# Four of sixteen gate chunks computed with the input projection by seven block products; fewer fill products afterwards

### What does this kernel compute?

```
proj = xm @ lp['w_in']
(qkv_a, gate_a, a_a, b_a, q_b, k_b, v_b, u_c, v_c, q_d, k_d, v_d, mgate) = jnp.split(proj, split_points(), axis=-1)
o_a = gdn_mixer(short conv of qkv_a, then a recurrence over chunks, forward and backward)
o_b = diff_attention(...)      # 4 heads with two softmaxes each
o_c = sgu_mixer(u_c, v_c, ...)
o_d = attend(...)              # 4 query heads, 2 key heads
br = jnp.stack([o_a, o_b, o_c, o_d], axis=2)
up = jnp.einsum('btnw,nwd->btnd', br, lp['w_branch'])
gt = jax.nn.sigmoid(mgate.reshape(B, T, N_BRANCH, D_MODEL))
merged = jnp.sum(gt * up, axis=2)
h = h + g1 * (merged @ lp['w_out'])
```

### What does the change do?

Per layer, four of the sixteen gate chunks become chunks 9 to 12 of the projection, made like its feature chunks: 28 products of 128x256 (seven block products of four) and 16 of 128x128 for the context tokens. Their results go to a buffer of two slots and from there to `gate_rows`. The fill products fall from 512 to 384 per layer, and so do the fixed counts. The block of the projection ends after the last of the four stores. The constants, the weights of the short convolution and two small vectors are loaded in the block of the projection instead of at the start of the recurrence or at the end of the experts' block. In the first layer, half of the first tile's turned columns are copied by VectorE instead of ScalarE, as the second layer had it already.

```
+        convw, dtb, alog = sm(700, CONV, NQKV), sm(580, 8), sm(588, 8)
+        GW, GM = 256, 4
         chunks = tok_chunks[:1] + [(0, 256), (256, 256), (512, 256)] + tok_chunks[1:]
-        is_feat = [at < QKV_COLS for at, _ in chunks]
+        FIRST_GATE = len(chunks)
+        chunks += [(GATE_COL + c * GW, GW) for c in range(GM)]
+        is_feat = [at < QKV_COLS or at >= GATE_COL for at, _ in chunks]
+        gate_out = ar(OALL, 2, 2, T)
...
-        GCHUNKS = 4 * D // GW
+        GCHUNKS = 4 * D // GW - GM
...
+            sp.dma_start(consts[:, P:CONST_WORDS], a["consts"][:, P:]).then_inc(S["consts_in"], 16)
+            for k in range(CONV):
+                sp.dma_start(convw[:, k, :], a["gdn_conv"][ds(layer, 1), k, :].rearrange("a (c p) -> p (a c)", p=P),
+                             allow_slow_non_contiguous=True).then_inc(S["conv_in"], 16)
...
+            def store_gates(n):
+                sp.wait_ge(S["pr_v"], (PRODUCTS - 1) * units_before[n + 1])
+                sp.wait_ge(S["cx_done"], base_c[n] + 2)
+                c = n - FIRST_GATE
+                sp.dma_start(gate_rows[2 * c:2 * c + 2].rearrange("f p t -> p f t"), gate_out[:, n % 2, :, :])\
+                  .then_inc(S[f"gst{n % 2}"], 16)
+
+            for n in range(FIRST_GATE, len(chunks) - 1):
+                store_gates(n)
             sp.wait_ge(S["pr_ps"], product_at(len(chunks) - 1, 4, 0))
             load_gate_weights(sp, S["gate_w"], 0, layer)
+            store_gates(len(chunks) - 1)
+            for j in range(2):
+                sp.wait_ge(S[f"gst{j}"], 16 * (GM // 2))
...
-                copy_turned(act, own, PN, 0)
+                copy_turned(act, own, PN, 0, range(KD // 2))
...
+                copy_turned_half(v, own, PN)
...
-            FILL_PRE = 22 * KD + 15
-            FILL_K, FILL_KK, FILL_X, FILL_T, FILL_U, FILL_S, FILL_Y = 2, 3, 3, 1, 1, 2, 2
+            FILL_PRE = 18 * KD + 7
+            FILL_K, FILL_KK, FILL_X, FILL_T, FILL_U, FILL_S, FILL_Y = 2, 2, 2, 1, 1, 1, 1
...
-                    fill(10 * KD + 6)
+                    fill(7 * KD + 6)
...
                         if t in (1, 3):
-                            fill(KD)
+                            fill(KD // 2)
...
                     ins.then_inc(G["g16_ps"], 1)
-                    fill(2 * KD)
+                    fill(KD + 4)
...
-                        fill(2 * KD if d == 0 else KD + 4)
+                        fill(KD + 4)
                     pe.wait_ge(G["x16"], 2 * (BW - 1))
...
-            item_fill = [0 if i >= NI else 3 if att_items[i][0] == 0 else 4 for i in range(NI + 1)]
+            item_fill = [0 if i >= NI else 1 if att_items[i][0] == 0 else 2 for i in range(NI + 1)]
...
-                        ahead = 2 if i and i + 1 < NI and not scored_with[i + 1] else 0
+                        ahead = min(2, item_fill[i]) if i and i + 1 < NI and not scored_with[i + 1] else 0
```

More of the change, by code:

```diff
@@ L309, in build @@
         N_NAMES = ("h_out gate_w w0 w1 w2 own_a own_v std xm nt_ps nt_done proj_ps evac_a evac_v aw rows_in mod_ps "
-                   "row_done stored_mod cx_ps cx_done pr_ps pr_a pr_v tsum ")
-        X_NAMES = "st0 st1 xt_ps xt_done h_ps sig hdn ht_ps ht_done y_ps y_v g2 fused y_half nt_v "
-        PN = sems("first", N_NAMES + "ctx_in lat_in ident_in consts_in cond_loaded sig cond_ready aw0 aw1 aw2 aw3 rows0_in mod0_ps row0_done "
+                   "row_done stored_mod cx_ps cx_done pr_ps pr_a pr_v tsum gst0 gst1 nt_v conv_in consts_in ")
+        X_NAMES = "st0 st1 xt_ps xt_done h_ps sig hdn ht_ps ht_done y_ps y_v g2 fused y_half "
+        PN = sems("first", N_NAMES + "ctx_in lat_in ident_in cond_loaded sig cond_ready aw0 aw1 aw2 aw3 rows0_in mod0_ps row0_done "
                            "cols_ps cols")
@@ L316, in build @@
         XF = sems("last", X_NAMES + "gain own_a own_v std done out")
-        G = sems("gdn", "conv_in tiny_in own_a own_v own_p conv sig silu sq ssq sqrt qkn tr_ps tr_done ab_abs "
+        G = sems("gdn", "own_a own_v own_p conv sig silu sq ssq sqrt qkn tr_ps tr_done ab_abs "
                         "ab_exp la gcol_ps gcols gexps g_ps kk_ps kq_ps gsub dt bt mm bs t_ps t_done u_ps x_new xt_half xt_new "
@@ L360, in result_blocks @@
             at, half = chunks[n][0], chunks[n][1] // 2
+            if n >= FIRST_GATE:
+                return [gate_out[:, n % 2, c, CTX + r * HALF:CTX + (r + 1) * HALF] for r in range(2) for c in range(2)]
             if is_feat[n]:
@@ L368, in context_result @@
             at, w = chunks[n]
+            if n >= FIRST_GATE:
+                return gate_out[:, n % 2, c, 0:CTX], psum[:, 3, 0:CTX]
             if is_feat[n]:
@@ L377, in product_out @@
             return psum[:, 4 + product_at(n, i, p) % 4, 0:HALF if is_feat[n] else chunks[n][1] // 2]
-        GW = 256
         HT = T // 2
-        GCHUNKS = 4 * D // GW
+        GCHUNKS = 4 * D // GW - GM
         PER_CHUNK = 2 * (GW // P)
@@ L388, in load_gate_weights @@
         def load_gate_weights(sp, sem, chunk, layer):
-            at = GATE_COL + chunk * GW
+            at = GATE_COL + (GM + chunk) * GW
             sp.dma_start(gw[chunk % 2], a["w_in"][ds(layer, 1), :, at:at + GW].rearrange("a (k p) n -> p (a k) n", p=P))\
@@ L420, in load_later_chunks @@
                     load_ada_half(sp, layer, 2 + m // 2, m % 2, slotN, S["aw"])
+            sp.dma_start(consts[:, P:CONST_WORDS], a["consts"][:, P:]).then_inc(S["consts_in"], 16)
+            for k in range(CONV):
+                sp.dma_start(convw[:, k, :], a["gdn_conv"][ds(layer, 1), k, :].rearrange("a (c p) -> p (a c)", p=P),
+                             allow_slow_non_contiguous=True).then_inc(S["conv_in"], 16)
+            for dst, src in ((dtb, a["gdn_dt_bias"][ds(layer, 1)].rearrange("a d h -> (a d h)")),
+                             (alog, a["gdn_a_log"][ds(layer, 1)].rearrange("a d h -> (a d h)"))):
+                sp.dma_start(dst, src.partition_broadcast(P)).then_inc(S["conv_in"], 16)
             sp.wait_ge(S["xm"], NT)
@@ L425, in load_later_chunks @@
             store_ada(sp, layer, 2, 3, rowsN, S["stored_mod"])
+            def store_gates(n):
[6 more added lines that the diff above has]
+                store_gates(n)
             sp.wait_ge(S["pr_ps"], product_at(len(chunks) - 1, 4, 0))
             load_gate_weights(sp, S["gate_w"], 0, layer)
+            store_gates(len(chunks) - 1)
+            for j in range(2):
+                sp.wait_ge(S[f"gst{j}"], 16 * (GM // 2))
+            sp.wait_ge(S["conv_in"], 16 * (CONV + 2))
+            sp.wait_ge(S["consts_in"], 16)
+            sp.wait_ge(S["stored_mod"], 16 * 2)
             sp.wait_ge(S["gate_w"], 32)
-            sp.wait_ge(S["stored_mod"], 16 * 2)
         def evacuate(t, copy):
@@ L451, in project @@
                 for k in range(k0, k1):
-                    if t == 0 and e and k == KD // 2:
+                    if t == 0 and k == KD // 2:
                         pe.wait_ge(S["nt_v"], 1)
@@ L548, in copy_even @@
                 c0, units = base_c[n], range(units_in[n])
+                if n == FIRST_GATE:
+                    act.wait_ge(S["mod_ps"], 6)
+                if n >= FIRST_GATE + 2:
+                    act.wait_ge(S[f"gst{n % 2}"], 16 * ((n - FIRST_GATE) // 2))
                 def first_products():
@@ L664, in _ @@
                 load_later_chunks(sp, PN, 0)
-                sp.wait_ge(PN["consts_in"], 16)
             @block.tensor
@@ L688, in _ @@
                 tile_std(own, PN, 0, junkP)
-                act.wait_ge(awP[3], 16)
-                act.dma_start(consts[:, P:CONST_WORDS], a["consts"][:, P:]).then_inc(PN["consts_in"], 16)
                 act.wait_ge(PN["cols"], 2)
-                copy_turned(act, own, PN, 0)
+                copy_turned(act, own, PN, 0, range(KD // 2))
                 act.wait_ge(PN["lat_in"], 16)
@@ L718, in _ @@
                 copy_cols(own, 6, PN["cols"])
+                own.settle(PN["cols"])
+                copy_turned_half(v, own, PN)
                 for t in range(1, NT):
@@ L735, in move_gates @@
                 half = (part % 2) * HT
-                sp.dma_start(gate_rows[c * (GW // P) + part // 2, :, half:half + HT], gout[:, i % 3, :])\
+                sp.dma_start(gate_rows[(GM + c) * (GW // P) + part // 2, :, half:half + HT], gout[:, i % 3, :])\
                   .then_inc(W[f"gs{i % 3}"], 16)
@@ L806, in build @@
             sig = ar(TMP, 2, CONV_OUT)
-            convw = ar(TMP + 1300, CONV, NQKV)
             oq = ar(TMP + 1300 + 32, 2, 256)
@@ L817, in build @@
             ekd = sm(500, NT, 16)
-            dtb, alog = sm(580, 8), sm(588, 8)
             def pos(t):
@@ L873, in _ @@
                     clear(sp, "gathers")
[L874 to L879, removed]
                     move_gates(sp, l, range((FILL_PRE + FILL_STEP) // KD))
@@ L1100, in _ @@
                         own.tell(nc.scalar.activation(sig[:, c % 2, :], qkv[:, c, :], ACT.Sigmoid), G["sig"])
-                        evac(c + 4)
```

(13 more changed lines are left out.)

### Where does the old version spend its time?

How to read it: one execution, slowest core, us unless ns; L and a number is a source line. 1 busy time by engine, 2 the same in 40 slices (tenths; PEclk the granted TensorE clock), 3 DMA queues, 4 the chain that set the end, 5 groups by cost and what they waited for, 6 DMA issues and landing times. The chain is left out here.

```text
span 2352.1 us, 34072 instructions
## 1 busy us (share of the span) xinstructions
PE 2185.1 (93%) x13440; PEld 1423.3 (61%) x13440; DVE 1025.8 (44%) x1970; ACT 557.0 (24%) x1166; POOL 589.3 (25%) x588
## 2 busy tenths in 40 slices
PE   5999999999999997899979999999999999969993
PEld 2788677776676754333348976777767766533331
DVE  1333656545554436122243337555645543442224
ACT  3100231123444411111130013121144443111111
POOL 0000202325000711666310001033420035046651
PEclk8999999999999999899989999999999999979997
DMA  9440221113111953988865122121221158079854
GB/s 356 173 177 19 65 67 63 51 42 123 46 46 57 329 206 150 389 329 340 295 226 203 48 57 84 59 72 51 76 81 38 36 207 282 37 297 355 314 212 172
DMA packets 191502, 366.20 MB, mean 156 GB/s; under 512 B 54816, under 2 KB 134368, under 8 KB 177520
## 3 DMA queue, kind: packets, MB, share of 16 engines
q1 hardware_dynamic: 137648, 205.05, 25.3%
q0 software_dynamic: 39168, 134.29, 15.1%
q10 hardware_dynamic: 14528, 24.69, 3.1%
HBM read 431.46 MB, written 54.10 MB: 206 GB/s over the span
## 5 line engine op out<-in xcount | busy, mean ns | idle before, releaser
L758 PE MATMUL psum<-arena,h 128*128 128x320 f32 x2048 | 618.7, 444 | 14.2 <-ACT h L776 8.5
L758 PEld LDWEIGHTS psum<-arena,h 128*128 128x128 f32 x2048 | 369.2, 191 | 156.6 <-issue 15.9
L2158 PE MATMUL psum<-arena 128*64 128x512 f32 x1152 | 262.7, 610 | 9.4 <-DMA arena<-in_moe_w,wrow 6.5
L1859 POOL DMA_INDIRECT arena<-in_moe_w,wrow x144 | 163.0, 1132 | 231.8 <-DVE wrow L2403 188.4
L2158 PEld LDWEIGHTS psum<-arena 128*64 128x64 f32 x1152 | 82.0, 140 | 165.1 <-issue 161.1
L471 PE MATMUL psum<-arena 128*128 128x207 f32 (+2 forms) x880 | 169.8, 349 | 0.0
L471 PEld LDWEIGHTS psum<-arena 128*128 128x128 f32 x880 | 156.3, 190 | 10.2 <-issue 5.0
L603 DVE TENSOR_TENSOR arena<-psum,arena 128x207 f32<-128x207 f32 (+2 forms) x154 | 59.7, 387 | 202.2 <-PE psum L471 201.4
L2035 PE MATMUL psum<-arena 128*128 128x512 f32 x320 | 141.2, 595 | 0.0
L2024 PE MATMUL psum<-arena 128*128 128x320 f32 x512 | 138.8, 433 | 1.9 <-ACT arena L2205 1.9
L2181 PE MATMUL psum<-arena 128*64 128x512 f32 x576 | 131.4, 598 | 0.9 <-ACT arena L2263 0.9
(11 more groups left out here) (360 smaller groups left out, 3118.9 us busy)
## 6 DMA issues: line engine op xcount, KB each, us to landing
arena<-in_ada_w SPq DMA_DIRECT2D x24, 2048.0 KB, 10.6
h<-in_w_in SPq DMA_DIRECT2D x32, 1024.0 KB, 5.4
gate_rows<-h SPq DMA_DIRECT2D x128, 160.0 KB, 1.8
arena<-gate_rows SPq DMA_DIRECT2D x16, 1280.0 KB, 12.1
y_rows<-arena ACTq DMA_DIRECT2D x72, 256.0 KB, 6.5
arena<-in_w_in SPq DMA_DIRECT2D x8, 1656.0 KB, 6.5
arena<-in_w_out SPq DMA_DIRECT2D x4, 2048.0 KB, 18.4
arena<-in_w_in SPq DMA_DIRECT2D x6, 1024.0 KB, 12.9
```

Source lines behind the costliest of these rows:

```text
L758: ins = nc.tensor.matmul(psum[:, gate_bank(i), 0:HT], gw[c % 2][:, k, f:f + P], gate_xt[:, k, half:half + HT], start=(k == 0), stop=(k == ...
L1859: nc.gpsimd.indirect_dma_start(out=wup[u % NS][:, i * 2048:(i + 1) * 2048], out_offset=None, in_=rows, in_offset=bass.IndirectOffsetOnAxis ...
L2158: ins = nc.tensor.matmul(psum[hf * HS:(hf + 1) * HS, 2 + j % 2, :], xgT[:, j % 2, c0:c0 + HS], w13[:, :, k, :], start=(k == 0), stop=(k == ...
```

### What were the times without the change?

| what | value |
|---|---|
| time, median of 3 runs | 2351.68 us |
| time of the profiled execution | 2354.35 us |
| span of the profiled execution | 2352.1 us |
| TensorE busy | 2185.1 us, 93% of the span |
| VectorE busy | 1025.8 us, 44% |
| ScalarE busy | 557.0 us, 24% |
| GpSimd busy | 589.3 us, 25% |
| mean granted TensorE clock | 0.972 |
| fill products (L758), both layers | 618.7 us in 2048 matmul instructions |
| one 160 KB gate store, issue to landing (median) | 1.8 us |

### Did it help?

Slower: a run takes 2.8% more time than it did.

The changed kernel took 2416.77 us (median of 4 runs, 2410.22 to 2421.49), the kernel before 2351.02 us in the same comparison: a ratio of 1.0276, 95% interval 1.0262 to 1.0291. It is slower by 66 us; 2384 us had been forecast, 33 us more than before.

What follows compares the result with a forecast made beforehand. TensorE, busy 93% of the span, was taken to bound the kernel where the change acts. The sum was 2352 - 22 (its work) + 57 (new idle time) - 3 (split copy, earlier loads) = 2384 us, range 2354 to 2402.

Steps and rivals of the forecast that it cites:

- The direction: Whole kernel: slower by over 0.2%, chance 0.76; within 0.2%, 0.08; faster by over 0.2%, 0.16.
- The price of what is removed: 128 fill products per layer fall away; at 0.301 us an instruction, two each, 256 of them are 154 us.
- the steps: Steps of the recurrence: the cuts in fill products were expected to be won.
- The price of what is added: Projection: eight chunks of 16.5 us each, 132 us in all.
- TensorE's work alone: Whole kernel, counting only products removed and added: a gain of 22 us.
- Idle time in the latent items: Attention: new idle time of 4.3 us per latent tile, 34 us for the eight latent tiles.
- Context items: Attention's context tiles, with fewer keys and two fills less, lose some 10 us.
- The recurrence: The balanced wait before the steps gets four fills less ahead of it: 2.4 us per layer, 5 in the sum.
- The ends of the blocks: The projection's block now ends after a 640 KB store: 4 us per layer, 8 in the sum.
- The start: Split copy at the start, together with the earlier loads: about 3 us less.

### Why was the prediction wrong?

The direction, and the main mechanism, were right: the change is slower because TensorE's products were moved out of idle time into a stretch where TensorE never waits. The size was half of what was measured: +33 us forecast, +66 us measured. Two terms of the sum failed. The fills taken away were priced at 154 us and are worth 138. And of their worth 49 us were expected to be lost in new idle time (34 in the latent items, 10 in the context items, 5 in the recurrence); 75 us were lost.

**The main cause.** The projection grows by 125 us (62.6 us per layer, TensorE busy without a gap), and the 256 fill products taken away, worth 138 us at 0.54 us each, give back only 63 us. More than four fifths of the loss lies in the items of attention: fills worth 74 us are gone there, and the items with what runs behind them got 10 us shorter. With nothing changed but the fill counts in those items, and the same products run behind them, the kernel before took 2413.82 us instead of 2351.96. With all fills kept and only the projection's new work added it took 2481.65 us, so taking away all fills is worth 65 us in the time itself. In an item with two softmaxes (a differential item) VectorE's two maxima, its combination and its copy of the previous output follow the scores and precede the transposition; a round of this chain takes 5.19 us with two fills beside it, and 5.29 us with four. The combination of an item does not need the next item's scores: it stands behind the next item's maxima only by VectorE's program order.

**The price of what is removed: wrong by 16 us.** It was put at 154 us, by 0.301 us of busy time for one fill instruction in the table of groups. The stretches say 138: twenty products fewer in the steps are 10.74 us. Busy time over count of a group that is interleaved with others depends on how the runs are cut, and came out as 0.319 us when the runs got shorter. The price of what is added had the same fault, 132 us for 125. On TensorE's work alone the change could gain 13 us, 1.6 us per chunk (32 x 0.54 - 15.65), and not 22.

**Idle time in the latent items: right in kind, too small.** I forecast 34 us of new idle time, with 0.3 us of slack per differential item read from the 0.3 us between the end of the combination and the weight load behind it. That distance is no slack: it is there as well when the load waits, 744.94 to 745.26 in the changed kernel, and it is filled by VectorE's copy of the previous output, 0.28 us, for which the load waits as well. The real slack was 0.10 us. In each layer 64 fills of the latent items, worth 34.7 us, are gone, 12 more stand behind the items for 6.5 us, and the stretch of the latent items got 4.2 us shorter (146.0 to 141.8 us): 24 us lost per layer, 48 us in all. (Four of the 64 fills run in the window of the context items; the split between this term and the next is uncertain by that, their sum of 64 us is not.)

**Context items: 10 us forecast, some 16 us measured.** Besides the waits, TensorE's clock fell here. In layer 0 the granted clock of the context items was 0.80 after 1.00, in layer 1 0.85, although no gap there is longer than 1.3 us; busy time fell by 4.1 us for 20 products fewer, worth 10.8. With the fills of all items of attention made twice in the changed kernel, the clock was 1.00 and the stretch 1.4 us shorter, with 12 products more. The Trainium skill, "TensorE: Matmul & The Clock Gate", section "Part 1: The HAM clock gate", says that the half-rate clock is what the array gets when it has been idle and that activity releases the full rate; the traces agree: where doubled fills or added products filled idle time, in these items and at the end of the projection, the granted clock there rose to 1.00. Idle time is not all of it: two stretches of the recurrence ran at half speed with no gap ahead of them.

**The recurrence: 5 us forecast, 9 measured, and in another place.** I forecast 2.4 us per layer of new idle time ahead of the steps, as that wait seemed balanced at 0.3 us. It stayed at 0.2 us: the sixteen fills taken away between the first wait and it, worth 17.3 us in both layers, gave back 16.0. What was not seen is the beginning. TensorE now reaches its first wait 2.4 us (4.8 us in layer 1) before ScalarE has the squares, and 24 fills per layer worth 13 us gave back 10.1 and 8.3 us. Even that is owed to the earlier loads: VectorE, whose convolution the squares need, began 11 us (10 us in layer 1) into the block before, when its small vectors had landed, and begins at once now; from its start to the first wait it takes 38.2 us before and 38.9 and 39.8 us after. So without the earlier loads these 48 fills would have given back next to nothing; that is read from the traces, and no run has the one without the other. In the steps all twenty fills per layer were won, as forecast. The clock cost about 5 us between the first wait and the steps, by estimate: 17.6 us at half speed in both layers against 6.8 before, half of the difference. Less idle time ahead of the steps made up for most of it (2.7 us before and 0.8 and 0.9 us after, in each layer).

The head of attention, where nothing was forecast, got 2.8 us longer in layer 1: ScalarE waited 10.4 us there for a store to `gate_rows`, and a fill waited 2.7 us for ScalarE.

**The ends of the blocks: 8 us forecast, 3.7 measured.** The last store of 640 KB holds the block up for 4.1 us, where 1.0 us was lost before in layer 0 and 3.5 us in layer 1. The start gave back 3.6 us; 3 had been forecast.

Taken together: 7 us less for the products, 4 us less for the ends and 1 us more back at the start, against 15 us less worth in what was removed, 14 us more lost in the latent items, 6 in the context items and 7 in the recurrence and the head of attention. That is the 30 us between the forecast of 2384 and the measured time, as the two spans give it.

### What carries over to other kernels?

A product that fills a wait costs little or nothing, and moving it to a place where TensorE never waits costs its full time there, even when a better algorithm makes it there 10% cheaper: before fills are cut, find the chain of the other engines through one period of the loop, and cut only what the period is longer than that chain. Price a product by the difference between two stretches with more and fewer of it, not by busy time over count of a group that is cut into short runs. The distance between an engine's end and the start of what waits for it is slack only beyond what the same pair shows when it does wait; look also for a second thing that the waiting engine needs.

The Trainium skill, "Perfetto Trace Analysis", section "Optimization Strategies", advises to speed up the engines that block the critical path when the matmul engine idles behind them. Here that would be VectorE in the items of attention; no run here tried it, nor the change of order that the program allows there, the combination of an item ahead of the next item's maxima.

### What did the runs show of the hardware?

The granted clock of TensorE falls to its lower level (1.2 of 2.4 GHz) behind quite short gaps: a gap of 4.1 us at the end of the projection was followed by 0.69 as the mean grant of the next 9.5 us, and it was 1.00 when eight products without use filled the gap. It also fell in the context items, a stretch with six gaps of 0.5 to 1.3 us between short products (0.80 over 34.7 us), but it did not fall at all in the latent items, where TensorE stood still for 20 of 142 us in 25 gaps of the same length between longer runs. And it fell with no gap over 0.3 us at all. In the kernel before it was at the lower level for 3.4 us from 341.5 us on, behind 3.8 us of 128x40 products; in the changed kernel for 6.8 us from 372.6 us on, 2.8 us into a row of 128x4 and 128x8 products. (In layer 1 the same row, from 1555.0 us on, was at the full clock, and the lower level came at 1574.1 us, behind the 128x40 products.)

A lower clock costs time where TensorE is the last to be ready. At the start of the recurrence it was not: VectorE was busy there for 36.55 of 39.0 us, and TensorE still waited 2.4 us at the end.
